# Query projections from split operands, parts of h joined on Pool tile by tile, decay chain and attention turn reordered

**Profile.** The page is one execution under the profiler, slowest core; times in us unless marked ns, Lnnn a source line. Parts: engine busy times, 40 slices in busy tenths (PEclk is TensorE's granted clock), DMA queues, the critical chain, the costliest instruction groups (busy, mean ns, idle before and its releaser), DMA issues.

```text
span 1081.2 us, 14129 instructions
## 1 busy us (share of the span) xinstructions
PE 989.8 (92%) x4840; PEld 772.0 (71%) x4840; DVE 841.7 (78%) x1015; ACT 659.6 (61%) x825; POOL 324.7 (30%) x258
## 2 busy tenths in 40 slices
PE   5999999999988999589999999999999999999930
PEld 4887754555556888478888888888888888888820
DVE  5663965587866665669898989998999989998935
ACT  7347354334444333349778787878787878787800
POOL 4000032233311122315543434435352535342000
PEclk9999999999998999889999999999999999999975
DMA  8500420000004000489999999999999999999848
GB/s 272 134 1 1 156 78 1 1 1 1 2 1 176 40 39 40 165 320 349 377 376 391 373 396 391 393 375 400 384 382 390 377 386 385 393 381 389 330 155 329
DMA packets 62708, 257.57 MB, mean 238 GB/s; under 512 B 20488, under 2 KB 22552, under 8 KB 38096
## 3 DMA queue, kind: packets, MB, share of 16 engines
q1 hardware_dynamic: 51120, 235.88, 57.1%
q0 software_dynamic: 9360, 17.03, 4.2%
q10 hardware_dynamic: 2192, 4.20, 1.0%
HBM read 248.98 MB, written 25.17 MB: 254 GB/s over the span
## 4 chain that ended last, share of the span: by engine, by line
PE 61%; DMA 4%; DVE 1%; ACT 1%; issue 0%; SPq 0%; POOLq 0%; DVEq 0%
PE bank L2006 32%; PE bank L2016 16%; PE bank L1969 7%; DMA ring<-assignment_rows 3%; PE bank L1996 3%; PE bank L1918 1%; PE bank L2028 1%; DMA ring<-in_moe_w_up_dram 1%; PE bank L1907 1%; DMA hT<-xn_scratch,idx 1%; DMA assignment_rows<-zA,asg 0%; DVE late L1670 0%; DVE w_lo L1477 0%; SPq L553 0%; ACT w_hi L998 0%
## 5 line engine op out<-in xcount | busy, mean ns | idle before, releaser
L1477 DVE TENSOR_TENSOR w_lo<-ring,w_hi 128x2048 fp32r<-128x2048 f32 x192 | 436.0, 2287 | 50.1 <-ACT w_hi L998 49.9
L998 ACT CAST w_hi<-ring 128x2048 fp32r<-128x2048 f32 x192 | 367.8, 1917 | 112.7 <-DMA ring<-in_moe_w_up_dram 57.1
L2006 PE MATMUL bank<-w_hi,x_hi 128*128 128x512 f32 x512 | 204.2, 399 | 3.7 <-DVE w_lo L1477 2.3
L2006 PE MATMUL bank<-w_hi,x_lo 128*128 128x512 f32 x512 | 201.0, 393 | 0.0
L2006 PE MATMUL bank<-w_lo,x_hi 128*128 128x512 f32 x512 | 200.3, 391 | 0.0
L1731 PE MATMUL bank<-ring,hT 128*128 128x512 f32 x256 | 114.8, 603 | 0.0
L2006 PEld LDWEIGHTS bank<-w_hi,x_hi 128*128 128x128 f32 x512 | 96.8, 189 | 24.0 <-issue 2.3
L693 POOL COPY asgc<-asg 128x1 int32 x28 | 42.7, 1525 | 231.3 <-ACT zA L1023 231.3
L2006 PEld LDWEIGHTS bank<-w_hi,x_lo 128*128 128x128 f32 x512 | 96.8, 189 | 21.0
L2006 PEld LDWEIGHTS bank<-w_lo,x_hi 128*128 128x128 f32 x512 | 97.0, 189 | 19.4
L1731 PEld LDWEIGHTS bank<-ring,hT 128*128 128x128 f32 x256 | 48.2, 193 | 57.3 <-issue 56.3
(11 more groups left out here) (324 smaller groups left out, 1622.8 us busy)
## 6 DMA issues: line engine op xcount, KB each, us to landing
ring<-in_moe_w_gate_dram SPq DMA_DIRECT2D x64, 1024.0 KB, 7.7
ring<-in_moe_w_up_dram SPq DMA_DIRECT2D x64, 1024.0 KB, 8.5
ring<-in_moe_w_down_dram SPq DMA_DIRECT2D x64, 1024.0 KB, 8.3
late<-in_x_dram SPq DMA_DIRECT2D x16, 512.0 KB, 7.6
ring<-assignment_rows SPq DMA_DIRECT2D x16, 512.0 KB, 6.2
ring<-in_w_in_dram SPq DMA_DIRECT2D x4, 1024.0 KB, 10.3
ring<-in_w_in_dram SPq DMA_DIRECT2D x2, 2048.0 KB, 9.6
ring<-in_w_out_dram SPq DMA_DIRECT2D x2, 2048.0 KB, 10.8
```

The lines of the kernel that those rows point to most:

```text
L998: nc.scalar.copy(w_hi[m][:, :], raw[m]).then_inc(e_hi, 1)
L1477: V.tensor_tensor(w_lo[m][:, :], raw[m], w_hi[m][:, :].bitcast(F32), ALU.subtract).then_inc(e_lo, 1)
L2006: last = M(bank[bk][:, :], l[b][:, xk], w[j][:, wk], start=(kk == 0 and n == 0), stop=(kk == KD - 1 and n == 2))
```

**Starting point.**

| what | us |
|---|---|
| time, median of 3 runs (lowest to highest) | 1085.76 (1084.07 to 1087.53) |
| the profiled execution, its own time | 1082.93 |
| its span | 1081.2 |
| PE busy | 989.8 (92%) |
| DVE busy | 841.7 (78%) |
| ACT busy | 659.6 (61%) |
| POOL busy | 324.7 (30%) |
| stage from 121 to 171 us: PE / DVE / ACT / POOL busy | 50.00 / 40.65 / 23.58 / 12.81 |
| stage from 209 to 330 us: PE / DVE / ACT / POOL busy | 108.19 / 90.63 / 54.21 / 34.05 |

**Task.**

```python
h = _rmsnorm(x, norm1_g[l])
z = h @ w_in[l]
a_x, a_g, b_q, b_k, b_v, b_g, b_a, c_q, c_k, c_v = jnp.split(z, splits, axis=-1)
y_a = _rglru_group(a_x, a_g, ...)
y_b = _gla_group(b_q, b_k, b_v, b_g, b_a, gla_wa2[l], gla_ba[l], gla_norm_g[l])
y_c = _swa_group(c_q, c_k, c_v, cos, sin, swa_q_norm_g[l], swa_k_norm_g[l], swa_sinks[l], swa_out_g[l])
x = x + jnp.concatenate([y_a, y_b, y_c], axis=-1) @ w_out[l]
x = x + _hier_moe(_rmsnorm(x, norm2_g[l]), ...)
```

**Modification.** The query projections use split operands (`Q_hi`, `Q_lo`, made by ScalarE and VectorE). The join of the two parts of `hT` moves from VectorE, where it was one run of eight, to Pool, where the join of a tile waits for that tile's query unit, and ScalarE's evacuation of the unit waits for the join. `zQ` and `zVG` swap places in `late`. The decay product of TensorE goes ahead of query unit 1, and its chain ahead of other work on ScalarE and VectorE. In the turn, three pieces of work change their order, and the products with GLA's state come behind those of `attT`. The load of `wO[1]` waits for the last query unit.

```diff
-        zVG = late[:, 0:NT * 512].rearrange("p (t c) -> p t c", t=NT)
-        zQ = late[:, NT * 512:NT * 512 + NT * QK].rearrange("p (t c) -> p t c", t=NT)
+        zQ = late[:, 0:NT * QK].rearrange("p (t c) -> p t c", t=NT)
+        zVG = late[:, NT * QK:NT * QK + NT * 512].rearrange("p (t c) -> p t c", t=NT)
...
+        Q_hi = over("Q_hi", ring_at + SLOT_B, KD * SWA_W)
+        Q_lo = over("Q_lo", ring_at + 3 * SLOT_B, KD * SWA_W)
# Pool
+            def hT_join(t):
+                pool.wait_ge(proj_ps, unit_q(t) + 1)
+                c = slice(t * P, (t + 1) * P)
+                nc.gpsimd.tensor_tensor(hT[:, :, c],
+                                        hT_hi[:, :].bitcast(F32).rearrange("p (k t) -> p k t", k=KD)[:, :, c],
+                                        hT_lo[:, t * D:(t + 1) * D].bitcast(F32).rearrange("p (k t) -> p k t", k=KD),
+                                        ALU.add).then_inc(hT_whole, 1)
             pool.wait_ge(c_late, C_LATE)
+            hT_join(0)
+            hT_join(1)
             qk_norm(0)
             pool.wait_ge(qk_gained, 1)
+            hT_join(2)
+            hT_join(3)
             pool.wait_ge(lru_sum, 1)
...
             qk_norm(1)
             pool.wait_ge(qk_gained, 2)
+            for t in range(4, Q_AHEAD):
+                hT_join(t)
...
                 if s + 2 < NT:
                     qk_norm(s + 2)
+                if s + Q_AHEAD < NT:
+                    hT_join(s + Q_AHEAD)
# ScalarE
             def evac_q(t):
                 u = unit_q(t)
+                act.wait_ge(hT_whole, t + 1)
+                nc.scalar.copy(zQ[:, t, SWA_W:QK], zK[:, t, :])
                 evac(u, ...)
-                if hf == 0:
-                    act.wait_ge(w_in_full[4], 16)
-                    gained(ring[:, 3, :], ring[:, 3, :], 512)
...
-            for t in range(2, 6):
+            def Q_round(k0):
+                for k in range(k0, k0 + 4):
+                    c = slice(k * SWA_W, (k + 1) * SWA_W)
+                    nc.scalar.mul(Q_hi[:, c], ring[:, 3, c], g1[:, k:k + 1]).then_inc(w_by_act, 1)
+            for t in range(2, 4):
                 evac_kv(t)
+            act.wait_ge(w_in_full[4], 16)
+            Q_round(0)
+            evac_kv(4)
+            Q_round(4)
+            evac_kv(5)
...
-            act.wait_ge(hT_whole, NT)
-            nc.scalar.copy(zQ[:, :, SWA_W:QK], zK)
             for t in range(2):
                 evac_q(t)
...
             nc.scalar.activation(GB[:, 1, :], GB[:, 1, :], ACT.Ln, bias=1.0).then_inc(gla_ln, 1)
-            for t in range(2, 4):
-                evac_q(t)
-            qk_square(1)
-            act.wait_ge(w_in_full[5], 32)
-            gained(ring[:, 4, :], ring[:, 4, :], 512)
+            evac_q(2)
             act.wait_ge(gla_b, 1)
...
-            for t in range(4, Q_AHEAD):
-                evac_q(t)
+            evac_q(3)
+            qk_square(1)
+            act.wait_ge(w_in_full[5], 32)
+            for k in range(KD):
+                c = slice(k * 512, (k + 1) * 512)
+                last = nc.scalar.mul(ring[:, 4, c], ring[:, 4, c], g1[:, k:k + 1])
+                if k == 3:
+                    evac_q(4)
+            last.then_inc(w_by_act, 1)
+            evac_q(5)
...
+                if s + 1 < NT:
+                    t1_evac(s + 1)
                 if s + 2 < NT:
                     qk_square(s + 2)
-                if s + 1 < NT:
-                    t1_evac(s + 1)
# VectorE
-            for t in range(NT):
-                hT_join(t)
+            for k in range(KD):
+                c = slice(k * SWA_W, (k + 1) * SWA_W)
+                dve.wait_ge(w_by_act, W_KVA + k + 1)
+                V.scalar_tensor_tensor(Q_lo[:, c], ring[:, 3, c], g1[:, k:k + 1], Q_hi[:, c].bitcast(F32), ALU.mult,
+                                       ALU.subtract).then_inc(w_by_dve, 1)
...
             qk_rope(0)
-            qk_reduce(1)
...
-            qk_scale(1)
...
-            qk_rope(1)
+            qk_reduce(1)
             dve.wait_ge(gla_prep, 4)
...
             expand_q(0)
+            qk_scale(1)
...
-                if 1 <= s < NT - 1:
+                if s < NT - 1:
                     qk_rope(s + 1)
...
+                if s >= 1:
+                    yb_evac(s - 1)
                 dve.wait_ge(att_ps, s + 1)
...
                 if s + 2 < NT:
                     qk_reduce(s + 2)
-                if s >= 1:
-                    yb_evac(s - 1)
# TensorE
+            def q_unit(t):
+                split_unit(unit_q(t), (Q_hi, Q_lo), SWA_W, t, first=W_KVA if t == 0 else None)
-            pe.wait_ge(w_by_act, W_Q)
-            token_unit(unit_q(0), wQ, 0).then_inc(proj_ps, 1)
+            q_unit(0)
...
-            token_unit(unit_q(1), wQ, 1).then_inc(proj_ps, 1)
             for hf in range(2):
                 pe.wait_ge(aT_out, hf + 1)
                 M(bank[2 + hf][:, :], wa2[:, :], GB[0:GLA_R, 3, hf * BANK:(hf + 1) * BANK],
                   start=True, stop=True).then_inc(alpha_ps, 1)
-            for t in range(2, 4):
-                token_unit(unit_q(t), wQ, t).then_inc(proj_ps, 1)
+            for t in range(1, 4):
+                q_unit(t)
...
                 pe.wait_ge(att_out, s + 1)
+                for h in range(GLA_H):
+                    M(bank[6][:, h * GLA_DV:(h + 1) * GLA_DV], attT[:, h, :],
+                      zVG[:, s, h * GLA_DV:(h + 1) * GLA_DV], start=(h == 0), stop=False, skip_group_check=True)
                 for c in range(2):
                     k = 2 * s + c
                     pe.wait_ge(st_ready, k + 1)
-                    M(bank[6][CHUNK * c:CHUNK * (c + 1), 0:256], GB[:, 1, k * CHUNK:(k + 1) * CHUNK],
-                      St[:, k % 4, :], start=True, stop=False, skip_group_check=True)
-                for h in range(GLA_H):
-                    last = M(bank[6][:, h * GLA_DV:(h + 1) * GLA_DV], attT[:, h, :], ...)
+                    last = M(bank[6][CHUNK * c:CHUNK * (c + 1), 0:256], GB[:, 1, k * CHUNK:(k + 1) * CHUNK],
+                             St[:, k % 4, :], start=False, stop=(c == 1), skip_group_check=True)
                 last.then_inc(o_ps, 1)
```

More of the change, by code:

```diff
@@ L381, in build @@
         PROJ_ALL = 36
-        W_QK, W_KVA, W_Q, W_VG = KD + 1, KD + 2, KD + 3, KD + 4
+        W_QK, W_KVA, W_Q, W_VG = KD + 1, KD + 2, 2 * KD + 2, 2 * KD + 3
         ROWS_X = 2 * NT
@@ L482, in _ @@
             sp_.dma_start(wO[0].rearrange("p (k n) -> p k n", k=KD), rows(w_out, 0, 512)).then_inc(w_in_full[0], 16)
-            sp_.dma_start(wO[1].rearrange("p (k n) -> p k n", k=KD), rows(w_out, 512, 512)).then_inc(w_in_full[1], 16)
             sp_.wait_ge(lru_y, 2)
             sp_.dma_start(wVG, rows(w_in, C_BV, 512)).then_inc(w_in_full[5], 16)
+            sp_.wait_ge(proj_ps, unit_q(NT - 1) + 1)
+            sp_.dma_start(wO[1].rearrange("p (k n) -> p k n", k=KD), rows(w_out, 512, 512)).then_inc(w_in_full[1], 16)
             def expert_rows(w, e):
@@ L1108, in hT_rest @@
                                 hT_tile(hT_hi[:, :].bitcast(F32), t, h), ALU.subtract).then_inc(rows_lo, 1)
[L1110 to L1115, removed]
             for t in range(4):
@@ L1712, in channel_unit, with split_unit @@
                 last.then_inc(proj_ps, 1)
-            def split_unit(u, w, n, t):
+            def q_unit(t):
+                split_unit(unit_q(t), (Q_hi, Q_lo), SWA_W, t, first=W_KVA if t == 0 else None)
+            def split_unit(u, w, n, t, first=None):
                 bank_free(u)
                 for k in range(KD):
+                    if first is not None:
+                        pe.wait_ge(w_by_dve, first + k + 1)
                     x_hi_ = hT_hi[:, k * T + t * P:k * T + (t + 1) * P]
@@ L1861, in _ @@
                 if s + Q_AHEAD < NT:
-                    token_unit(unit_q(s + Q_AHEAD), wQ, s + Q_AHEAD).then_inc(proj_ps, 1)
+                    q_unit(s + Q_AHEAD)
                 pe.wait_ge(proj_out, unit_vg(s) + 1)
@@ L1877, in _ @@
                     pe.wait_ge(st_ready, k + 1)
-                    M(bank[6][CHUNK * c:CHUNK * (c + 1), 0:256], GB[:, 1, k * CHUNK:(k + 1) * CHUNK],
-                      St[:, k % 4, :], start=True, stop=False, skip_group_check=True)
-                for h in range(GLA_H):
-                    last = M(bank[6][:, h * GLA_DV:(h + 1) * GLA_DV], attT[:, h, :],
-                             zVG[:, s, h * GLA_DV:(h + 1) * GLA_DV], start=False, stop=(h == GLA_H - 1),
-                             skip_group_check=True)
+                    last = M(bank[6][CHUNK * c:CHUNK * (c + 1), 0:256], GB[:, 1, k * CHUNK:(k + 1) * CHUNK],
+                             St[:, k % 4, :], start=False, stop=(c == 1), skip_group_check=True)
                 last.then_inc(o_ps, 1)
@@ L1956, in _ @@
                     if t == 0:
-                        pe.wait_ge(w_by_dve, W_KVA + 4 * h + 4)
+                        pe.wait_ge(w_by_dve, W_Q + 4 * h + 4)
                     if t >= 1:
```

**Estimate beforehand.** The prediction took TensorE as nearly always busy, with shorter work counting only where no other engine comes last. Its terms, +7 us ahead of the loop, +5 in turns 0 and 1, -7 in usual turns, gave about 1091 us, between 1081 and 1098.

**After the run.** Change in run time: +0.83%.

The changed kernel takes 1094.26 us (median of 4 runs, 1092.21 to 1096.75) against 1086.36 us for the kernel before (4 runs, 1084.07 to 1087.53). The ratio is 1.0083, with a 95% interval of 1.0063 to 1.0104: slower, by 7.9 us in the medians and by 9 us in the ratio and in the two profiled executions.

A forecast was written before the change was run, and what follows sets the result against it.

The forecast's parts named there:

- Shorter query units: TensorE's eight query units: each falls from 7.03 to about 5.5 us, 1.5 us less, counting only where no other engine comes last.
- The scores start 7 us later: Ahead of the loop: ScalarE's evacuation opening the first scores, at 171.65 us before, comes some 7 us later behind Pool's joins.
- the last decay factor: Ahead of the loop: it comes perhaps 3 us earlier, but reduce, power, scale, gains and two joins follow in a row.
- the join holds the square of the output: Turns 0 and 1: Pool's join behind waiting gains holds ScalarE's square about 6 us, costing 2.5 us net each, 5 together.
- The new order inside the turn: Six usual turns: waits of 0.82 us before the kv products and 0.42 us on the state vanish, saving about 7 us.
- The way to the other side: Whole chain comes forward, joins hide under query units: near 1070 us; chance of faster by over 0.3% is 0.22.

**Why the prediction was right, and which term was too small.**

The prediction was 1091 us, between 1081 and 1098 us; the measurement was 1094.3 us, against 1086.4 us for the kernel before. Some names: a query unit is TensorE's product that makes the queries of one tile, the value unit the one that makes a tile's value and gate, and the kv products update GLA's state once a turn of the attention loop; the steps are the times from the kv products of one turn to those of the next.

**The main cause of the slowdown is the place of the joins in Pool's queue.** The add that puts the two parts of `hT` together was moved to Pool, behind `qk_norm`, whose gains wait for a scale of VectorE; ScalarE may not evacuate a query unit before its join, and all that stands behind that evacuation waits with it. With nothing changed but the place of the joins (ahead of `qk_norm`, still on Pool) the kernel took 1082.0 us instead of 1094.3 us, and 0.9963 of the kernel before instead of 1.0083. Ahead of the loop the change had also made the queue in front of the joins longer: VectorE's reduce and scale for `qk_norm(1)` went behind the decay factors, and the scale ran at 170.08 us instead of 161.64 us. No run put these two back alone, so their share is not told apart from that of the joins' place.

Point by point:

- *Shorter query units save 1.5 us each, but count only where no other engine comes last.* A unit fell from 7.03 us to 5.46 us. Ahead of the loop (six of the eight units) none of it arrived: TensorE waited 3.67 us for ScalarE to free the bank of the last early unit, and then 9.31 us, ahead of the first scores, for what ScalarE evacuates behind the last early unit.
- *The scores start 7 us later, because reduce, power, scale, gains and two joins follow the last decay factor in a row.* Right: 7.4 us. The last decay factor came 2.3 us earlier (166.4 us instead of 168.7 us; 3 us were forecast), and the second join ended at 177.5 us. With the two joins alone put ahead of `qk_norm(1)` the scores came 5.65 us earlier, and the kernel took 1088.4 us.
- *In turns 0 and 1 the join holds the square of the output about 6 us longer, which costs 2.5 us net in each, 5 us together.* The hold was right (ScalarE's square of GLA's output lay 9.0 us behind the kv products instead of 3.4 us). **This is the term that was mis-sized**: from the first scores to the kv products of turn 2 the changed kernel lost 9.2 us, not 5 us. Of that, 1.7 us lie ahead of the kv products of turn 0, and the next two steps lost 3.5 us and 4.0 us (27.05 and 21.59 us instead of 23.59 and 17.61 us). What the prediction had at nothing is TensorE's lower clock behind the waits. In turn 0 the value unit took 9.36 us instead of 7.13 us and the scores ahead of it 2.0 us instead of 1.1 us, which is 3.1 us and more than the 1.6 us that the shorter query unit saved. In turns 1 and 2 the stretch between TensorE's late wait of 2.94 us and the next unit or kv products took 4.60 and 4.88 us, against 2.92 and 3.09 us with the joins first, 1.7 and 1.8 us more. Together that is 6.6 us, more than the 4.2 us missing from the forecast: by these rows the forecast of 5 us would have been too large without the clock.

  With nothing changed but the joins put first in the turns, the two steps got back 4.0 us each (23.05 and 17.59 us) and the kernel took 1087.1 us. The steps are then still no better than before the change: the saving of the turn's new order does not show in them. With Pool's order and ScalarE's wait both mended they were 22.5 and 17.0 us; the second has no query unit in it and compares with the 15.9 us of a turn without a join. That last 1.1 us a turn is by the trace VectorE's update of the state, which takes 1.6 us beside a join and 0.5 us otherwise. It is no part of the changed kernel's loss, for there the joins came after the updates (0.48 us at 200.44 us, the join at 205.20 us).
- *The new order inside the turn saves about 1.2 us in each of six usual turns, 7 us.* The sum was right: 7.2 us from the kv products of turn 2 to the output projection. It is more per turn in fewer turns: three steps fell from 17.6 us to 15.9 or 16.0 us, one stayed at 17.0 us, the last fell from 16.8 us to 15.5 us, and 1.0 us lies behind it. The order of the turn alone, put into the kernel before, took 1073.9 us instead of 1085.5 us; there the first two steps gained 2.5 us as well, which the joins swallowed in the changed kernel.
- *The way to the other side was that the joins hide under query units, with a time near 1070 us.* It did not happen as the change stands, but the mended orders come close: with the early joins ahead of `qk_norm(1)`, power, join and gains in this order in the turns, and evacuations that wait only for the joins under their own columns, the kernel took 1076.0 us. This is not told apart from the 1073.9 us of the turn's order alone (0.9903 of the kernel before, interval 0.9875 to 0.9931, against 0.9885, interval 0.9850 to 0.9921). So split query units and the join on Pool, even with their waits mended, showed no gain of their own. That agrees with the first scores, which then started at 172.96 us against 172.72 us before, and with the output projection, which started at 320.05 us in both.

Open is how much of the loss ahead of the loop comes from the earlier joins. By the trace they held the decay chain in two ways. The decay product of TensorE ran 7.7 us earlier than before (128.40 us instead of 136.05 us), but ScalarE's first exponential of it started 2.6 us later (143.18 us instead of 140.58 us), as ScalarE had waited 7.73 us until 138.54 us for the join of tile 1, which took the last 2.39 us of that. And VectorE was slower beside joins: three of its operations were longer by 2.1, 2.2 and 1.6 us, of which only the last lies on that chain, and so do the scans behind it, longer by 0.9 us together. No run took either away by itself.

**What to carry to other kernels.**

Work that is moved to a slack engine takes its place in that engine's queue: look at what stands in front of it and what that waits for, then at what the consumer's engine holds back behind the wait. An average load of 30% says nothing on this. Before a wait is written as "the whole tile", see which bytes the consumer overwrites; and measure a reordering that takes away waits of the bounding engine by itself, as it can be worth more than the larger change it came with. Price a wait of TensorE with the slower clock behind it, and not by its length alone.

**What the runs showed of the hardware.**

**A join on Pool and VectorE's operations on two SBUF operands shut each other out.** The changed kernel's joins on Pool, and VectorE beside them:

```profile
127.44 2.56 POOL L620 TENSOR_TENSOR hT<-hT_hi,hT_lo 128x1024 f32<-128x1024 f32 x1 [99.16 <-PE bank L1752]
136.12 2.39 POOL L620 TENSOR_TENSOR hT<-hT_hi,hT_lo 128x1024 f32<-128x1024 f32 x1 [6.12 <-PE bank L1752]
```

```profile
126.57 1.23 DVE L1246 TENSOR_TENSOR zA<-uc,zA 128x1024 f32<-128x1024 f32 x1
127.71 3.37 DVE L1243 TENSOR_TENSOR zA<-zA,ring 128x1024 f32<-128x1024 f32 x1
...
136.15 3.44 DVE L1253 SCALAR_TENSOR_TENSOR ring<-ring 128x1024 f32<-128x1024 f32 x1
```

A VectorE operation of 1024 elements from SBUF, 1.2 us long elsewhere, took 3.4 us beside a join and ended 1.1 us behind the join's end: it waited for the whole of it. The other way round, a join that met four such operations of VectorE took 5.88 us instead of 2.35 us (with the early joins moved ahead of `qk_norm(1)`, one fence for each engine):

```profile
162.79 5.88 POOL L620 TENSOR_TENSOR hT<-hT_hi,hT_lo 128x1024 f32<-128x1024 f32 x1
```

```profile
161.78 4.63 DVE L1304 SCALAR_TENSOR_TENSOR ring<-ring,zG 128x1024 f32<-128x1024 f32 x4
```

The join ends 2.26 us behind the last of the four, about its own length alone: all four went ahead of it, also the three that started after 162.79 us. VectorE's product that reads one operand from PSUM kept its 0.42 us beside a join. The Trainium skill, "SBUF — State Buffer", section "Who interferes with whom", says that a VectorE instruction with two SBUF inputs and a GpSimd instruction that reads SBUF contend for a shared port pair as an exclusive lock, and that the one that starts later blocks fully. The trace agrees for VectorE behind a join and for the operand in PSUM. For the join behind four operations it agrees that the join was blocked, but there it also let pass three operations that started later than it.

**TensorE's clock fell behind idle time, and cost more work behind it.** Granted clock by stretch (us, busy time and instruction count of PE, PEld, DVE, ACT and POOL, granted clock, DMA share, GB/s), first the changed kernel, then the one with every join moved ahead and the waits relaxed:

```profile
171.00:190.00 19.00, 9.90 (x29) 5.23 (x30) 5.95 (x18) 7.52 (x28) 6.58 (x5) 0.64 0.00 1
210.00:220.00 10.00, 6.50 (x26) 4.19 (x25) 8.16 (x21) 5.04 (x22) 1.72 (x4) 0.70 0.00 0
```

```profile
171.00:190.00 19.00, 17.36 (x81) 10.75 (x79) 8.70 (x21) 7.61 (x29) 9.02 (x8) 1.00 0.00 0
```

Behind 9.31 us of idle time the stretch has a mean granted clock of 0.64, between the levels of 1.2 and 2.4 GHz, and the value unit took 9.36 us; behind 3.56 us it took 8.97 us; behind 1.10 us the clock was 1.00 and the unit took 7.13 us. The second stretch lies in turn 1, where TensorE waited 2.94 us up to 215.95 us; the product behind the transposes took 1.91 us instead of 1.02 us. In the kernel before the clock is 1.00 in both stretches. Waits of TensorE of 2.94, 3.56 and 9.31 us so cost about 2 to 3 us more than their own length. The Trainium skill, "TensorE: Matmul & The Clock Gate", section "What's actually happening", says that the throttled state is the default and activity releases it; these rows fit that.
